# A tile-wise router on one core: where the third of a tile's four query products stands in TensorE's order

## The diff under test

The third product of a later tile (tile 2, 3 and 4) is taken from between `picks` and `gates` and put behind `gates`, directly in front of the fourth.

```diff
     o = queries(0, range(4)) + queries(1, range(4))
     for t in range(DT):
         if t:
-            o += queries(t + 1, (3,))
-        o += queries(t + 2, (0, 1)) + [("picks", L, t)] + queries(t + 2, (2,))
+            o += queries(t + 1, (2, 3))
+        o += queries(t + 2, (0, 1)) + [("picks", L, t)]
         if L == 0:
             o += next_ada()
         o.append(("gates", L, t))
         if L == 0:
             o += next_ada()
-    o += queries(TILES - 1, (3,)) + [("htok", L)]
+    o += queries(TILES - 1, (2, 3)) + [("htok", L)]
     while len(done) < len(late):
```

## What the kernel has to compute

```python
def peer(h, wq, keys, u, v):
    q = (x @ wq).reshape(t, PEER_HEADS, 2, PEER_HALF)
    sc = jnp.einsum('thpc,hpnc->thpn', q, keys).astype(jnp.float32)
    s_top, i_top = lax.top_k(sc, PEER_TOPK)
    cand = (s_top[:, :, 0, :, None] + s_top[:, :, 1, None, :]).reshape(t, PEER_HEADS, PEER_TOPK * PEER_TOPK)
    cs, ci = lax.top_k(cand, PEER_TOPK)
    ...
    idx = i1 * PEER_N_KEYS + i2
    g = jax.nn.softmax(cs, axis=-1).astype(h.dtype)
    ...
        a = jnp.einsum('thkd,td->thk', u[ii], xi)
        act = jax.nn.gelu(a, approximate=False) * gi
        return jnp.einsum('thk,thkd->td', act, v[ii])
```

## Where the time went without the edit

| what | value |
|---|---|
| median time | 3288.73 us |
| the profiled execution: own time / span | 3288.43 us / 3286.6 us |
| TensorE matmul busy | 3143.8 us (96%) |
| VectorE busy | 2875.1 us (87%) |
| ScalarE, GpSimd busy | 1086.4 us (33%), 1965.0 us (60%) |
| VectorE's one-hots waiting for the gates' matmuls, layer 0 | 14.3 us, 3 times |
| the same, layer 1 | 2.8 us, once |
| VectorE's first search operation waiting for ScalarE's copy of scores, layer 0 / layer 1 | 16.7 us, 3 times / 17.4 us, 4 times |
| load of one query chunk, median to landing | 8.0 us |
| store of one gate half (4 MB), median to landing | 11.7 us |

### Profiler output for the unedited kernel

One profiled execution on the slowest core, in us unless ns is written; L12 is line 12 of the kernel. 1 busy time (PEld: TensorE's weight loads), 2 busy tenths in 40 slices (PEclk: granted clock), 3 DMA queues, 4 the chain that ended last, 5 costly groups with the idle time before them and its releaser, 6 DMA issues.

```text
span 3286.6 us, 49470 instructions
## 1 busy us (share of the span) xinstructions
PE 3143.8 (96%) x15562; PEld 2560.4 (78%) x15562; DVE 2875.1 (87%) x5487; ACT 1086.4 (33%) x1661; POOL 1965.0 (60%) x1479
## 2 busy tenths in 40 slices
PE   7898999989999999999999699969999999999998
PEld 4464556659999999999988357659999999999997
DVE  2655189989999999999999689999999999999998
ACT  3122123333333333333333323333333333333333
POOL 0000046767778887767775047777777877777673
PEclk8999999989999999999999799989999999999998
DMA  5131156589999999999998254479999999999995
GB/s 212 52 118 65 74 201 263 230 331 404 408 403 410 403 404 385 410 401 396 401 394 316 101 193 192 199 287 400 409 409 410 400 402 388 408 401 406 409 405 216
DMA packets 247961, 1044.87 MB, mean 318 GB/s; under 512 B 22977, under 2 KB 72897, under 8 KB 205249
## 3 DMA queue, kind: packets, MB, share of 16 engines
q0 software_dynamic: 147456, 536.94, 41.3%
q1 hardware_dynamic: 100416, 506.86, 39.2%
HBM read 990.49 MB, written 53.22 MB: 318 GB/s over the span
## 4 chain that ended last, share of the span: by engine, by line
PE 70%; DVE 11%; issue 8%; DMA 8%; POOL 2%; ACT 1%; DVEq 1%; POOLq 0%; SPq 0%; ACTq 0%
PE bankA L1422 8%; PE bankA L1424 8%; PE bankA L1423 8%; PE bankA L1376 6%; PE bankD L1435 5%; PE bankD L1436 5%; PE bankD L1434 5%; DMA hT<-in_v,idxc 3%; DVE wch L1209 3%; PE bankA L1436 3%; PE bankA L1435 3%; PE bankA L1517 3%; PE bankA L1434 3%; PE bankD L1344 2%; PE bankD L1563 2%
## 5 line engine op out<-in xcount | busy, mean ns | idle before, releaser
L1422 PE MATMUL bankA<-hh,uh 128*128 128x384 f32 x2048 | 688.5, 336 | 24.0 <-DVE ul L1193 24.0
L1424 PE MATMUL bankA<-hh,ul 128*128 128x384 f32 x2048 | 688.6, 336 | 0.0
L1423 PE MATMUL bankA<-hl,uh 128*128 128x384 f32 x2048 | 687.2, 336 | 0.0
L613 POOL DMA_INDIRECT hT<-in_v,idxc x320 | 465.5, 1455 | 175.2 <-issue 69.2
L613 POOL DMA_INDIRECT hT<-in_u,idxc x320 | 466.1, 1457 | 166.4 <-issue 84.5
L739 ACT ACTIVATE wt<-bankA 128x384 f32<-128x384 f32 x256 | 126.0, 492 | 972.6 <-PE bankA L1424 972.6
L579 POOL TENSOR_TENSOR mask<-mask,topf 128x1024 f32<-128x1024 f32 x36 | 84.1, 2360 | 605.0 <-DVE mask L1120 605.0
L1209 DVE SCALAR_TENSOR_TENSOR wch<-hT,a,wch 128x1024 f32<-128x1024 f32 x320 | 399.2, 1276 | 16.1 <-DMA hT<-in_v,idxc 15.9
L1422 PEld LDWEIGHTS bankA<-hh,uh 128*128 128x128 f32 x2048 | 385.7, 188 | 34.3 <-issue 23.7
L1435 PE MATMUL bankD<-vl,wh 128*128 128x512 f32 x1024 | 399.8, 390 | 0.0
L1436 PE MATMUL bankD<-vh,wl 128*128 128x512 f32 x1024 | 399.3, 390 | 0.0
(11 more groups left out here) (207 smaller groups left out, 5652.5 us busy)
## 6 DMA issues: line engine op xcount, KB each, us to landing
uraw<-in_uT SPq DMA_DIRECT2D x128, 1024.0 KB, 16.1
vraw<-in_vP SPq DMA_DIRECT2D x128, 1024.0 KB, 7.9
wch<-in_wq SPq DMA_DIRECT2D x32, 2048.0 KB, 8.0
gates_scratch<-gbuf SPq DMA_DIRECT2D x12, 4096.0 KB, 11.7
wch<-gates_scratch SPq DMA_DIRECT2D x64, 768.0 KB, 16.4
wch<-in_ada SPq DMA_DIRECT2D x21, 2048.0 KB, 8.3
wch<-in_qkv SPq DMA_DIRECT2D x3, 2048.0 KB, 8.2
hT<-in_u,idxc POOLq DMA_INDIRECT x320, 9.9
```

The source lines that it names most:

```text
L613: pool.indirect_dma_start(out=row_buf[slot], out_offset=None, in_=table.rearrange("l e d -> (l e) d"), in_offset=bass.IndirectOffsetOnAxis ...
L1422: pe.matmul(abank[c], hi, hh[:, k, :], start=k == 0, stop=False)
L1423: pe.matmul(abank[c], hi, hl[:, k, :], start=False, stop=False)
L1424: last = pe.matmul(abank[c], lo, hh[:, k, :], start=False, stop=k == K - 1)
```

## On the chip

New time over old: 1.0175, so slower.

The changed kernel takes 3338.62 us in the median of 4 runs (three at 3338.01 to 3339.07, one at 3349.42), beside 3285.99 us (4 runs, 3283.14 to 3288.82) for the kernel before. The ratio is 1.0175, with a 95% interval of 1.0163 to 1.0187; the quotient of the two medians is 1.0160, or +52.6 us. The profiled execution has a span of 3336.4 us against 3286.6: +49.8 us.

A forecast was written before the change was run, and what follows sets the result against it. The prediction took TensorE and VectorE to set the pace in turns in the two routing stretches. Layer 0's +24 us and layer 1's +12 us made +36 us, 3325 us, with a range of 3306 to 3340.

The forecast's parts named there:

- VectorE's wait for the gates: In front of a gate stage, VectorE's idle time goes once per layer: 3.67 us, and 2.8 us in layer 1.
- There is no slack in layer 0 for another 7 to 8 us: Layer 0, behind the gates: the third product delays the fourth, whose scores VectorE's second search needs, by 7 to 8 us.
- The chunk behind the stores lands 16.7 us after its issue: Layer 0: the fourth product's weights, issued behind the gate stores, arrive late, as another chunk did, 16.7 us from issue.
- Layer 1, +12 us: Layer 1: the fourth product comes 8 us later against some 3 us of slack, +5 three times, less 2.8.
- +9 us for each of two tile periods, +10 at the end, less 3.67: Layer 0's loss from the late chunk and moved product, less the gate wait saved: +24 us.
- The wait for scores: Layer 0: VectorE idles about 15 us in each of three tiles, as the fourth product starts some 19 us after the gates.
- Part of that TensorE waited already: Layer 0: some of VectorE's 15 us per tile was not counted as new, leaving +9, +9 and +10 us.

## Looking back

### Why the prediction had the causes right and layer 0 too small

The main cause of the slowdown is shown: in layer 0 the weight chunk of the fourth query product comes too late. In the new order it is issued behind the gate stores and behind the modulation unit that has to free its buffer, at 525.68 us instead of 489.66 in the first tile, and TensorE waits 8.9 us for it in each of three tiles. With every product in its old place and only this chunk put behind the stores, the kernel took 3331.23 us, 48.3 us more than the kernel before. With the changed order, and the chunk put back in front of the second store, it went from 3338.62 to 3311.72 us. Of these 26.9 us, 20.7 lie in the routing of layer 0, which lost 35.3 us; most of the rest lies in a stretch that varies by itself.

The other part is the third product itself, which now stands between the gate stage and the fourth product, whose scores VectorE's second search needs. With the change in layer 1 alone, where no fourth product waits for its chunk, the kernel was 10.8 us slower. In layer 0 the two parts do not add, since the third product fills some of the wait for the chunk: routing there lost 45.9 us with the late chunk alone and 35.3 us with both. With the chunk back in front of the second store, 14.6 us of the 35.3 remained, with some 2 us of wait for the chunk in each tile still among them; what the product alone costs in layer 0 was not measured.

- **The forecast of slower, 3325 us with a range of 3306 to 3340, held in direction; the loss was put at 36 us and was 52.6.** The median of 3338.62 us lies at the upper end of the range; the ratio of 1.0175 points above it.
- **The only gain is VectorE's wait for the gates, once in each layer, 3.67 us and 2.8 us: the place was right, the amounts were not.** In layer 0 the waits for the gates fell in all three tiles, from 14.3 to 2.6 us; in the first tile 3.67 us became 1.1 us, and the gate stage started 5.7 us earlier, at 486.20 instead of 491.88. In layer 1 they did not fall (2.8 us before, 3.0 after). TensorE idled 5.0 us in front of the first gate stage there, and from 2005 to 2009 its granted clock was 0.50. The third product had run while VectorE was still searching, so little could be won by taking it away from there.
- **"There is no slack in layer 0 for another 7 to 8 us": right.** The second search had started without a wait at 542.59 before. With the chunk back in front of the second store, it still waited 9.0 us in that tile.
- **The chunk behind the stores lands 16.7 us after its issue: right, to the tenth.** The figure came from another chunk that was issued behind a store in the kernel before, and the moved one took 16.7 us as well.
- **Layer 1, +12 us: the size was right, in part by luck.** Routing there lost 10.7 us. The forecast was 5 us three times, less 2.8. The three waits for scores were 3.77, 3.75 and 1.81 us, 5.7 us less than that in all, and the 2.8 us did not go: two errors that partly cancel. The gate stages also became longer, from 35.6 to 36.2 us before to 37.1 to 37.7 after.
- **Layer 0, "+9 us for each of two tile periods, +10 at the end, less 3.67", or +24 us: too small, and this is the step that failed; it measured +35.3 us.** From one gate stage's start to the next, the periods grew from 77.5 and 76.2 us to 90.7 each, by 13.2 and 14.5 us, and the end by 13.3; less the 5.7 us at the start this makes 35.3 us. Of the 11 us that were missing, about 6 lie in the wait for scores and about 4 in what was taken off it:
  - The wait for scores was put at about 15 us in each tile; it was 17.4, 18.5 and 15.5 us, 51.3 in all instead of 45. The fourth product carries the third one's transposes and scores in its middle, so from its start to the end of its own scoring it takes longer: 11.1 us before (530.14 to 541.19), 12.4 us with the chunk in front of the second store.
  - TensorE's clock was taken as constant, and this is a part of the longer wait. After the idle time of 8.9 us the granted clock was 0.50 from 542 to 545, the lower level of 1.2 GHz, and the same piece of work took 14.0 us, some 1.6 us more than with the chunk in front of the second store, where the clock stayed at 1.00 in this tile. The Trainium skill, page "TensorE: Matmul & The Clock Gate", section "What's actually happening", gives those two levels, the lower one for an array that has been idle; the trace agrees, with 0.50 behind the wait.
  - "Part of that TensorE waited already" took 6, 6 and 5 us off the three waits, with no row for the amount; with the 3.67 us this is 20.7 us. VectorE's waits for the gates gave only 11.7 us back. In the first period this adds up on VectorE: 75.25 us before, plus 17.36 of new waits for scores, less 2.56 of waits for the gates, gives 90.05, and 90.30 was measured. The 51.3 us less the 11.7 make 39.6; the 4.3 us from there to 35.3 came back in front of the first gate stage (1.3 us) and behind the third one's start, and their cause was not traced.

The rest of the difference is not put down to the change: 4.0 us belong to the stretch between the two routing stretches, which took from 1135.4 to 1143.8 us in five profiled kernels with the same work in it, and 2.8 us lie between the medians (+52.6) and the two profiled executions (+49.8).

### What to carry to other kernels

When an order of units also decides where loads and stores stand in one engine's sequence, moving a unit across a store moves its weights too: list the sequence of issues for the new order before costing the compute, and keep a load that something waits for in front of a large store. A product that runs while the next engine is busy elsewhere costs little where it is (here 3.67 us in the first tile); moved behind the stage, in front of a result that is awaited, it costs what exceeds the slack there. When a wait is forecast, count what the clock gives up behind it, here some 1.6 us for a wait of 8.9. When a part of a forecast wait is taken off because something waited there already, look up that wait in the rows.

### What the runs showed of the hardware

A 2 MB chunk that was issued 0.4 us in front of a 4 MB store landed in 10.0 us, and the store in 19.3; behind the store, issued 1.2 us after it, the chunk took 16.7 us and the store 12.5. The median of all such loads is 8.0 us. The place in the sequence decided, although both transfers were under way together. The Trainium skill, page "DMA: Bandwidth & Descriptors", section "Queues, rings and completion order", says that each DMA engine consumes the descriptors of one ring in order; the two landing times agree with it.

An idle time of 8.9 us before the fourth product left TensorE's granted clock at 0.50 in the 3 us that followed, while one of 2.2 us left it at 1.00: the first two instructions behind the wait took 2.05 us in the one case and 1.10 us in the other. The length of the idle time alone did not settle it: in the next tile of the same kernel, with the chunk in front of the second store, an idle time of 2.1 us was followed by 1.94 us for those two instructions, with a granted clock of 0.53 from 616.8 to 618. The clock in the changed kernel, then in the first tile of the kernel with the chunk in front of the second store, and a row from that one's second tile:

```profile
core 0: us, PE busy (x) PEld busy (x) DVE busy (x) ACT busy (x) POOL busy (x), PEclk, DMA share, GB/s
542.00:545.00 3.00, 2.52 (x6) 1.42 (x7) 0.00 (x0) 0.00 (x0) 2.92 (x2) 0.50 1.02 437
...
535.00:538.00 3.00, 2.81 (x10) 1.60 (x11) 3.00 (x11) 0.59 (x1) 0.00 (x0) 1.00 1.14 494
...
616.77 1.94 PE L1377 MATMUL bankA<-wch,hT 128*128 128x512 f32 x2 [2.09 <-DMA wch<-in_wq]
```
